# Ten-unit ring of raw expert weights, experts written out, and a gate stage that works from raw rows

## The chip, the cores and the metric

The kernel runs on one core of a Trainium2 chip. TensorE (PE, with its weight loads as PEld), VectorE (DVE), ScalarE (ACT), GpSimd (POOL) and SyncE (SP) work side by side and meet at semaphores. Tensors lie in HBM; transfers into and out of the on-chip memory run on 16 DMA engines, and are issued here from SP's queue, from POOL's (the indirect ones) and from ACT's. The metric is the time of one execution on the device, in microseconds, as the median of several runs.

## The reference

One encoder block over 1024 tokens of width 1024, in float32. The change lies in its second half:

```python
h = rms_norm(x, norm_ffn_g)
x = x + ec_moe(h, w_router, w_e_gate, w_e_up, w_e_down)
gate = sigmoid(rms_norm(x, norm_ple_g) @ w_ple_gate)
x = x + gate * (p @ w_ple_proj)
return rms_norm(x, final_norm_g)

def ec_moe(h, ...):                       # 16 experts, each takes its 128 best tokens
    aff = softmax(h @ w_router); vals, idx = top_k(aff.T, 128)
    xg = h[idx]
    o = (silu(xg @ w_gate) * (xg @ w_up)) @ w_down        # 1024x512, 1024x512, 512x1024 per expert
    return zeros_like(h).at[idx].add(o * vals)
```

## The kernel before

Every matrix product is made in three passes: each operand is split into a high part (rounded by a copy on ACT to the type fp32r) and a low part (operand minus high part, on DVE), and PE adds high times high, low weights times high, and high weights times low. So each weight of an expert passes through ACT once and through DVE once before PE can use it.

The stages follow each other with all engines meeting in between. The last four are:

**The output projection** (up to 694 us of the span), which writes the residual stream `x_acc` and the normalised rows `h_ffn` to HBM.

**Routing and embedding** (`route_and_embed`, 694 to about 748 us). DVE picks the 128 tokens of each expert in 16 rounds. Beside it PE, ACT and DVE compute `ple = p @ w_ple_proj` in eight tiles of 128 tokens, and SP stores them. The stage also begins the experts: SP loads the weights of expert 0 and, one unit per stored tile, of expert 1, and ACT and POOL split expert 0 (its last unit is split by DVE at the end).

**The experts** (`experts`, 748 to about 1079 us). The weights of an expert come as six units of 1 MB: GATE (units 0 and 1), UP (2 and 3), DOWN (4 and 5), each 128 partitions x 2048. There are six raw slots `ex_raw`, six high slots `ex_w_hi` and six low slots `ex_w_lo`, one per unit. `ExpertSlots.load` on SP waits until DVE has split the slot's former content (`lo_ready`), then issues the next load. One turn of expert e on PE is: gate(e), the four transposes of a(e-1) (`a_columns`), up(e), the eight transposes of the gathered rows of e+1 (`columns`), down(e-1). ACT and DVE split, in a turn, UP of e, then DOWN of e-1, then GATE of e+1; between them stand the small steps on `a`, `sil` and `x`. ACT's `scale_out` writes the scaled output `ex_o` at the end of the turn, and POOL adds it to `x_acc` with an indirect DMA that accumulates (`scatter`); another indirect DMA of POOL fetches the rows of a coming expert (`gather`). There is one buffer `ex_o` and one `ex_xg`, so that a scatter must land before the next output is written. The turns of experts 2 to 14 are one hardware loop on each engine. The DOWN weights of expert 15 go into the GATE slots.

**Gate stage** (`embed_and_finish`, built on `project`, about 1081 us to the end). It loads `w_ple_gate` in 16 pieces and splits them, and treats `x_acc` tile by tile: load, sum of squares, `rstd`, scaling by `rstd` and the gain on DVE (`eg_h`), eight transposes on PE, high and low parts, 48 matmuls. Sigmoid, product with `ple`, residual add, and the final norm run one or two tiles behind on ACT and DVE. SP stores.

The wait on which the raw slots turn is this one, in `load`:

```python
if not first:
    engine.wait_ge(self.lo_ready[u], turn)
engine.dma_start(self.view(self.raw, u, chunks), part...).then_inc(self.raw_in[u], 16)
```

## Time and profile before

| what | value |
|---|---|
| median of 3 runs | 1201.62 us (1201.33 to 1202.77) |
| the profiled execution, its own time | 1203.84 us |
| its span in the trace | 1201.7 us |
| mean granted PE clock in the span | 0.932 of full speed |
| PE / PEld busy | 1039.8 / 872.5 us (87% / 73%) |
| DVE / ACT / POOL busy | 736.9 / 709.5 / 229.9 us |
| DMA traffic | 186.94 MB |

The busy shares are means over stages with different limits, so they say little; what matters is the stretch from 694 us to the end, stage by stage. Times inside the trace are in us from the start of the span. A clock of 1.00 is 2.4 GHz, one of 0.50 is 1.2 GHz. "Share" of DMA is the mean busy share of the 16 engines; a little over 1 is full. Ends of matmuls are modelled, so starts are compared.

### The profile page before, as it was taken

How to read it: one execution, taken by the hardware profiler on the slowest of the kernel's cores; microseconds unless marked ns; L12 is line 12 of the kernel's file. 1: busy time of each engine (PE TensorE's matmuls, PEld its weight loads, DVE VectorE, ACT ScalarE, POOL GpSimd, SP SyncE). 2: the span in 40 equal slices, each digit the busy share in tenths (PEclk: the TensorE clock that was granted, in tenths of full speed). 3: DMA queues.
4: the chain of work that ended last, by engine and by line, in shares of the span. 5: the costliest groups of instructions: out<-in, count | busy, mean ns of one | idle time of the engine just before them, and what ended most of it. 6: DMA issues, size and time to landing. Idle time of an engine off the chain costs nothing. (4 is left out here: it accounts for less than half of the span.)

```text
span 1201.7 us, 16410 instructions
## 1 busy us (share of the span) xinstructions
PE 1039.8 (87%) x5483; PEld 872.5 (73%) x5483; DVE 736.9 (61%) x1148; ACT 709.5 (59%) x1219; POOL 229.9 (19%) x592
## 2 busy tenths in 40 slices
PE   7999997478999999975999754799999999946996
PEld 5899996367878788864878643578787787735884
DVE  6355555357676767745434376468888888825554
ACT  7566666257677777745332253367778777726654
POOL 3633432041212021000000054022123222110000
PEclk9999998679999999996999769799999999987998
DMA  8210100200000000008332288379999999929343
GB/s 284 92 32 27 32 10 10 63 1 1 1 1 19 1 17 0 19 17 283 135 129 105 88 322 306 127 238 386 386 377 397 376 391 382 380 53 350 123 148 115
DMA packets 80254, 186.94 MB, mean 156 GB/s; under 512 B 7182, under 2 KB 17433, under 8 KB 80194
## 3 DMA queue, kind: packets, MB, share of 16 engines
q1 hardware_dynamic: 74128, 169.30, 38.1%
q0 software_dynamic: 4608, 16.78, 5.5%
q8 instruction: 33, 0.54, 0.2%
q10 hardware_dynamic: 1458, 0.11, 0.1%
q14 instruction: 27, 0.22, 0.1%
HBM read 156.79 MB, written 31.47 MB: 157 GB/s over the span
## 5 line engine op out<-in xcount | busy, mean ns | idle before, releaser
L2103 DVE TENSOR_TENSOR ex_w_lo<-ex_raw,ex_w_hi 128x2048 fp32r<-128x2048 f32 x90 | 202.6, 2289 | 52.7 <-ACT ex_w_hi L2051 52.7
L2051 ACT ACTIVATE ex_w_hi<-ex_raw 128x2048 fp32r<-128x2048 f32 x90 | 167.9, 1908 | 13.3 <-PE ex_gp L1988 9.2
L1290 ACT ACTIVATE la_pt_hi<-la_turned 128x512 fp32r<-128x512 f32 x128 | 70.8, 596 | 48.8 <-PE la_turned L1172 47.8
L1426 DVE TENSOR_TENSOR la_pt_lo<-la_turned,la_pt_hi 128x512 fp32r<-128x512 f32 x128 | 82.4, 685 | 27.4 <-ACT la_pt_hi L1290 26.8
L1418 DVE TENSOR_REDUCE la_mx<-la_score 128x1 f32<-128x1024 f32 x64 | 77.7, 1214 | 3.9 <-PE la_score L1163 3.9
L1282 ACT ACTIVATE la_probs<-la_score,la_nm 128x1024 f32<-128x1024 f32 x64 | 71.6, 1119 | 8.1 <-DVE la_nm L1420 8.0
L1172 PE MATMUL la_turned<-ident,la_probs 128*128 128x128 f32 x512 | 69.8, 275 | 5.3 <-DVE la_qk_lo L1413 2.9
L1172 PEld LDWEIGHTS la_turned<-ident,la_probs 128*128 128x128 f32 x512 | 58.5, 142 | 17.3 <-DVE la_qk_lo L1413 6.4
L559 PE MATMUL mx_prod<-mx_w_hi,mx_xT_hi 128*128 128x512 f32 (+2 forms) x192 | 69.5, 362 | 0.1
L561 PE MATMUL mx_prod<-mx_w_hi,mx_xT_lo 128*128 128x512 f32 (+2 forms) x192 | 66.2, 345 | 0.0
L560 PE MATMUL mx_prod<-mx_w_lo,mx_xT_hi 128*128 128x512 f32 (+2 forms) x192 | 66.2, 345 | 0.0
L2017 PE MATMUL ex_op<-ex_w_hi,ex_a_hi 128*128 128x512 f32 x128 | 51.3, 400 | 15.3 <-DVE ex_w_lo L2103 13.7
L328 PE MATMUL oq_prod<-oq_w_hi,oq_hT_hi 128*128 128x512 f32 x128 | 53.1, 415 | 5.6 <-DVE oq_w_lo L243 3.3
L1161 PE MATMUL la_score<-la_qk_hi 96*128 96x512 f32 x128 | 56.7, 443 | 1.4 <-DVE la_qk_lo L1413 1.4
L932 DVE TENSOR_TENSOR mx_pt_lo<-mx_colp,mx_pt_hi 128x384 fp32r<-128x384 f32 (+1 forms) x64 | 32.4, 522 | 40.4 <-ACT mx_pt_hi L757 40.4
L1986 PE MATMUL ex_gp<-ex_w_hi,ex_x_hi 128*128 128x512 f32 x128 | 51.8, 405 | 5.7 <-DVE ex_x_lo L2107 5.7
L328 PE MATMUL eg_prod<-eg_w_hi,eg_hT_hi 128*128 128x512 f32 x128 | 51.6, 403 | 3.3 <-DVE eg_w_lo L243 3.3
L742 ACT ACTIVATE mx_s<-mx_s,mx_nm 128x384 f32<-128x384 f32 (+1 forms) x64 | 37.3, 583 | 28.8 <-DVE mx_nm L920 28.8
L1184 PE MATMUL la_otp<-la_pt_hi,la_v 128*128 128x512 f32 x128 | 52.0, 406 | 0.8 <-ACT la_ot L1297 0.8
L329 PE MATMUL oq_prod<-oq_w_lo,oq_hT_hi 128*128 128x512 f32 x128 | 51.8, 405 | 0.0
L330 PE MATMUL oq_prod<-oq_w_hi,oq_hT_lo 128*128 128x512 f32 x128 | 51.7, 404 | 0.0
L1986 PE MATMUL ex_up<-ex_w_hi,ex_x_hi 128*128 128x512 f32 x128 | 51.5, 402 | 0.0
(321 smaller groups left out, 2901.7 us busy)
## 6 DMA issues: line engine op xcount, KB each, us to landing
ex_raw<-in_w_e_gate_dram SPq DMA_DIRECT2D x32, 1024.0 KB, 13.3
ex_raw<-in_w_e_up_dram SPq DMA_DIRECT2D x32, 1024.0 KB, 13.2
ex_raw<-in_w_e_down_dram SPq DMA_DIRECT2D x32, 1024.0 KB, 12.7
mx_rows<-in_x_dram SPq DMA_DIRECT2D x8, 512.0 KB, 3.6
oq_rows<-y SPq DMA_DIRECT2D x8, 512.0 KB, 6.1
oq_w_raw<-in_w_out_dram SPq DMA_DIRECT2D x16, 256.0 KB, 8.5
op_res<-in_x_dram SPq DMA_DIRECT2D x8, 512.0 KB, 4.6
x_acc<-op_xo SPq DMA_DIRECT2D x8, 512.0 KB, 2.8
```

The lines of the kernel that those rows point to most:

```text
L328: pe.matmul(out, x_hi, w_hi[:, k, c:c + n], start=(k == 0), stop=False)
L559: pe.matmul(out, x_hi, w_hi[:, k, c:c + n], start=(k == 0), stop=False)
L560: pe.matmul(out, x_hi, w_lo[:, k, c:c + n], start=False, stop=False)
L561: last = pe.matmul(out, x_lo, w_hi[:, k, c:c + n], start=False, stop=(k == KC - 1))
L1172: done = pe.transpose(bank(u, b, last)[:, c * P:(c + 1) * P], probs[:, u % 2, k * P:(k + 1) * P], ident[:, :])
L1282: act.activation(probs[:, u % 2, :], score[u % 2][:, :], ACT.Exp, bias=nm[:, u:u + 1], scale=SC, accum_out=den[:, u:u + 1]).then_inc(p_rea ...
L1290: act.activation(pt_hi[:, g % 2, 4 * b:4 * b + 4, j * P:(j + 1) * P], bank(u, b, last)[:, :].rearrange("p (k q) -> p k q", k=4), ACT.Copy) ...
L1418: dve.reduce_max(mx[:, u:u + 1], score[u % 2][:, :], AX).then_inc(mx_ready, 1)
L1426: dve.tensor_tensor(here(pt_lo), bank(u, b, last)[:, :].rearrange("p (k q) -> p k q", k=4), view32(here(pt_hi)), ALU.subtract).then_inc(lo ...
L1986: pe.matmul(out[:, :], xh, hi[:, c, :], start=(k == 0), stop=False)
L2051: act.activation(w_hi[:, u, :], raw[:, u, :], ACT.Copy).then_inc(hi_ready[u], 1)
L2103: dve.tensor_tensor(w_lo[:, u, :], raw[:, u, :], view32(w_hi[:, u, :]), ALU.subtract).then_inc(lo_ready[u], 1)
```

## The change

1. **A ring.** The six raw slots become a ring of ten. The order of all loads is a list written at build time (`order`): 96 expert units and then four units of `w_ple_gate`. Load m goes to slot m mod 10 and waits for the split of load m-10. The high and low slots stay six, and now belong to the whole rest of the kernel, since the gate stage uses them.
2. **Routing stage.** SP issues loads 0 to 14 there without waiting for stores. `ple` is stored from ACT's queue. The embedding's weights use ring slot 9 and the high and low slot 5, so that the last unit of expert 0 (DOWN, second half) is split at the start of the experts stage.
3. **The turn.** On ACT and DVE, the first half of UP is split at the end of the turn before, and the first half of DOWN is split ahead of `a_columns`. `scale_out` runs in the next turn, behind UP. The loops are written out; gather and scatter take their token columns and gate values directly (three small POOL copies per expert go away).
4. **Gate weights.** `w_ple_gate` is loaded behind the last expert weights and split, times the gain `norm_ple_g`, into the UP and DOWN slots at the end of the experts stage. SP loads the gain in column form first (`ple_gain`).
5. **Gate stage.** PE transposes the raw rows of `x_acc`; `rstd` enters as the scale of the sigmoid. Rows stay on the chip for the residual add (no second load). The last steps work on halves of 512 columns.

```diff
@@ ExpertSlots
-        self.raw = sb(nc, ctx, "ex_raw", [P, 6, 4 * FF])
+        self.ring = sb(nc, ctx, "ex_raw", [P, self.RING, 4 * FF])          # RING = 10, STARTED = 15
...
+        self.order = [(u, 0, u) for u in self.ALL] + [(u, 1, u) for u in self.GATE] + [(self.UP[0], 1, self.UP[0])]
+        for e in range(1, NE):
+            self.order += [(self.UP[1], e, self.UP[1])]
+            if e >= 2:
+                self.order += [(u, e - 1, u) for u in self.DOWN]
+            if e + 1 < NE:
+                self.order += [(u, e + 1, u) for u in self.GATE] + [(self.UP[0], e + 1, self.UP[0])]
+        self.order += [(u, NE, d) for u, d in zip(self.GATE, self.DOWN)]
+        self.order += [(u, NE, 6 + i) for i, u in enumerate(self.UP)]
+        self.order += [(u, NE - 1, 8 + i) for i, u in enumerate(self.DOWN)]
...
+        if m >= self.RING:
+            before_u, before_turn, _ = self.order[m - self.RING]
+            engine.wait_ge(self.lo_ready[before_u], before_turn + 1)
@@ route_and_embed, sync
-            slots.load(sp, slots.ALL, 0, first=True)
-            for t in range(T):
-                sp.wait_ge(po_ready, 2 * (t + 1))
-                sp.dma_start(ple[t * P:(t + 1) * P, :], po[:, t % 2, :]).then_inc(stored[t % 2], 16)
-                if t >= 2:
-                    slots.load(sp, slots.ALL[t - 2:t - 1], 1)
+            for m in range(slots.RING - 1):
+                slots.load(sp, m)
+            sp.wait_ge(w_lo_ready, 1)
+            slots.load(sp, slots.RING - 1)
+            for m in range(slots.RING, slots.STARTED):
+                slots.load(sp, m)
@@ route_and_embed, scalar
+                act.wait_ge(po_ready, 2 * (t + 1))
+                act.dma_start(ple[t * P:(t + 1) * P, :], po[:, t % 2, :]).then_inc(stored[t % 2], 16)
@@ route_and_embed, vector
-            split_slot(dve, slots.ALL[-1])
@@ experts, sync
-            ... (slots.load by turns, in a loop)
+                sp.dma_start(ple_gain[:, :], norm_ple_g.rearrange("(k p) -> p k", p=P)).then_inc(ple_gain_in, 16)
+            for m in range(slots.STARTED, len(slots.order)):
+                slots.load(sp, m)
@@ experts, gpsimd
-                pool.tensor_copy(take[:, :], tokens[:, bass.ds(e, 1)]).then_inc(take_ready, 1)
...
-                pool.tensor_copy(gate_col[:, :], gates[:, bass.ds(e, 1)])
-                pool.tensor_copy(put[:, :], tokens[:, bass.ds(e, 1)]).then_inc(put_ready, 1)
@@ experts, scalar (vector has the same order of splits)
             def turn(e, first=False, last=False):
-                split(UP, e)
+                split(UP[1:], e)
+                if not first:
+                    scale_out(e - 2, first=(e == 2))
+                    split(DOWN[:1], e - 1)
                 a_columns(e - 1)
                 if not first:
-                    split(DOWN, e - 1)
+                    split(DOWN[1:], e - 1)
                 silu(e)
                 if not last:
                     x_columns(e + 1)
                 split(GATE, e + 1)
-                scale_out(e - 1, first=first)
+                if not last:
+                    split(UP[:1], e + 1)
...
-            with act.Fori(2, NE - 1) as e:
+            for e in range(2, NE - 1):
                 turn(e)
...
             turn(NE - 1, last=True)
+            scale_out(NE - 2)
             a_columns(NE - 1)
+            act.wait_ge(ple_gain_in, 16)
+            next_weights(UP)
             scale_out(NE - 1)
+            next_weights(DOWN)
@@ embed_and_finish, written anew; tensor and the last tile
+            transposes(0)                    # waits for rows_in[0] alone
+            for t in range(T):
+                product(t, 0)
+                if t + 1 < T:
+                    transposes(t + 1)
+                product(t, 1)
...
+            gate(T - 1, 1)                   # scalar
+            act.activation(one[:, 1:2], one[:, 0:1], ACT.Sqrt)
+            final_squares(T - 1, 0)
+            final_squares(T - 1, 1)
+            final_root(T - 1)
...
+            act.activation(xn[:, (T - 1) % 2, half(1)], sg[:, (T - 1) % 2, half(1)], ACT.Copy,
+                           scale=frstd[:, T - 1:T]).then_inc(xn_tail, 1)
```

The order on ACT in a middle turn, before (the loop body, from the split of UP on; `ex_w_hi x2` are the two halves of a matrix, `ISA` and `REGISTER_ALU` belong to the loop):

```order
L2051 ACTIVATE ex_w_hi<-ex_raw 128x2048 x2
L2064 ACTIVATE ex_a_hi<-ex_ap 128x512
L2046 ISA
L2048 REGISTER_ALU
L2051 ACTIVATE ex_w_hi<-ex_raw 128x2048 x2
L2058 REGISTER_ALU
L2060 ACTIVATE ex_sil<-ex_gp 128x512
L2054 REGISTER_ALU
L2055 ACTIVATE ex_x_hi<-ex_xp 128x1024
L2046 ISA
L2051 ACTIVATE ex_w_hi<-ex_raw 128x2048 x2
```

And in the changed kernel, a whole turn from the scaling of an output to the next one:

```order
L2080 ACTIVATE ex_o<-ex_op,gates 128x512 x2
L2060 ACTIVATE ex_w_hi<-ex_raw 128x2048
L2073 ACTIVATE ex_a_hi<-ex_ap 128x512
L2060 ACTIVATE ex_w_hi<-ex_raw 128x2048
L2069 ACTIVATE ex_sil<-ex_gp 128x512
L2064 ACTIVATE ex_x_hi<-ex_xp 128x1024
L2060 ACTIVATE ex_w_hi<-ex_raw 128x2048 x4
```

One split (DOWN, first half) now stands ahead of `ex_a_hi` and one behind it, where both stood behind it; the four in a row are GATE and UP of the next expert.

The end of the experts and the first steps of the gate stage on ACT in the changed kernel, from the splits of the last DOWN weights on (`ple_gain` marks the gate weights):

```order
L2060 ACTIVATE ex_w_hi<-ex_raw 128x2048 x2
L2080 ACTIVATE ex_o<-ex_op,gates 128x512 x2
L2073 ACTIVATE ex_a_hi<-ex_ap 128x512
L2118 ACTIVATE ex_w_hi<-ex_raw,ple_gain 128x1024 x4
L2080 ACTIVATE ex_o<-ex_op,gates 128x512 x2
L2118 ACTIVATE ex_w_hi<-ex_raw,ple_gain 128x1024 x4
L1929 UNCONDITIONAL_BRANCH
L2288 UNCONDITIONAL_BRANCH
L2328 ACT_TABLE_LOAD
L2328 ACTIVATE ef_one<-ef_one 128x1
L2295 ACTIVATE ef_hT_hi<-ef_colp 128x512 x2
```

Eight half-unit activations for the gate weights now stand around the last scaled output, and the gate stage's first large step is the high part of the transposed rows; before, sum of squares and root came first.

The last tile on DVE, before:

```order
L2211 TENSOR_TENSOR ef_sg<-ef_sg,ef_pr 128x1024
L2216 TENSOR_TENSOR ef_xs<-ef_sg,ef_xr 128x1024
L2203 SCALAR_TENSOR_TENSOR ef_xn<-ef_xs,ef_rstd,ef_gain 128x1024
L2220 TENSOR_SCALAR ef_ms<-ef_ss 128x1
L2222 RECIPROCAL ef_inv<-ef_ms 128x1
L2203 SCALAR_TENSOR_TENSOR ef_xn<-ef_xs,ef_rstd,ef_gain 128x1024
```

And in the changed kernel:

```order
L2376 TENSOR_TENSOR ef_sg<-ef_sg,ef_pr 128x512
L2381 TENSOR_TENSOR ef_xs<-ef_sg,ef_rows 128x512
L2376 TENSOR_TENSOR ef_sg<-ef_sg,ef_pr 128x512
L2381 TENSOR_TENSOR ef_xs<-ef_sg,ef_rows 128x512
L2421 TENSOR_TENSOR ef_sg<-ef_xs,ef_gain 128x512
L2422 TENSOR_TENSOR ef_sg<-ef_xs,ef_gain 128x512
L2386 TENSOR_SCALAR ef_fms<-ef_fss 128x1
L2391 RECIPROCAL ef_frstd<-ef_froot 128x1
L2427 TENSOR_SCALAR ef_xn<-ef_sg,ef_frstd 128x512
```

The normalisation of tile 6 no longer stands between the last tile's add and its statistics, and each wide step is cut in two.

## Rows read from the trace of the kernel before

**Rows 1.** Stretches: length, busy of PE, PEld, DVE, ACT, POOL, PE clock, DMA share, GB/s.

```profile
832.02:850.70 18.68, 17.93 (x85) 14.75 (x84) 15.81 (x10) 14.31 (x11) 4.66 (x5) 1.00 1.05 385
...
1080.75:1093.20 12.45, 1.97 (x8) 1.60 (x9) 3.62 (x7) 5.86 (x11) 0.00 (x0) 0.50 0.86 305
1093.20:1189.90 96.70, 96.09 (x440) 79.08 (x440) 53.76 (x75) 57.63 (x89) 0.00 (x0) 0.98 0.50 179
```

**Rows 2.** Timeline of PE, one turn: start, us, what, idle before and releaser.

```profile
832.90 0.39 PE L1986 MATMUL ex_gp<-ex_w_hi,ex_x_hi 128*128 128x512 f32 x1
...
844.28 1.03 PE L1976 MATMUL ex_xp<-ident,ex_xg 128*128 128x128 f32 x8
846.06 0.47 PE L2017 MATMUL ex_op<-ex_w_hi,ex_a_hi 128*128 128x512 f32 x1 [0.75 <-DVE ex_w_lo L2103]
```

**Rows 3.** Timeline of ACT and of DVE in the same turn.

```profile
838.98 0.60 ACT L2064 ACTIVATE ex_a_hi<-ex_ap 128x512 fp32r<-128x512 f32 x1 [1.58 <-PE ex_ap L2000]
839.48 3.71 ACT L2051 ACTIVATE ex_w_hi<-ex_raw 128x2048 fp32r<-128x2048 f32 x2
...
841.42 4.49 DVE L2103 TENSOR_TENSOR ex_w_lo<-ex_raw,ex_w_hi 128x2048 fp32r<-128x2048 f32 x2 [0.70 <-ACT ex_w_hi L2051]
...
848.21 4.49 DVE L2103 TENSOR_TENSOR ex_w_lo<-ex_raw,ex_w_hi 128x2048 fp32r<-128x2048 f32 x2 [0.56 <-ACT ex_w_hi L2051]
```

**Rows 4.** DMA view, GATE loads issued in 832:850, 888:906, 925:943 us: last number landing.

```profile
ex_raw<-in_w_e_gate_dram SPq DMA_DIRECT2D x2, 1024.0 KB, 12.4
...
ex_raw<-in_w_e_gate_dram SPq DMA_DIRECT2D x2, 1024.0 KB, 13.5
...
ex_raw<-in_w_e_gate_dram SPq DMA_DIRECT2D x2, 1024.0 KB, 14.2
```

**Rows 5.** Timeline of SP, GATE loads of two turns, five turns apart.

```profile
925.52 2.56 SPq L1689 DMA_DIRECT2D ex_raw<-in_w_e_gate_dram  x2
...
1020.74 2.55 SPq L1689 DMA_DIRECT2D ex_raw<-in_w_e_gate_dram  x2
```

**Rows 6.** Timeline of PE, first matmul of the turns of experts 2 and 15.

```profile
795.37 0.47 PE L1986 MATMUL ex_gp<-ex_w_hi,ex_x_hi 128*128 128x512 f32 x1
...
1041.06 0.39 PE L1986 MATMUL ex_gp<-ex_w_hi,ex_x_hi 128*128 128x512 f32 x1
```

**Rows 7.** Timeline of POOL, start of the experts; DMA view, a load of 4-byte pieces.

```profile
749.64 1.21 POOL L1944 DMA_INDIRECT ex_xg<-h_ffn,ex_take  x1 [0.93 <-POOL ex_take L1939]
754.15 0.18 POOL L1939 COPY ex_take<-tokens 128x1 uint32<-128x1 uint32 x1 [3.30 <-DMA ex_xg<-h_ffn,ex_take]
...
la_pos_i<-in_positions_dram ACTq DMA_DIRECT2D x1, 4.0 KB, 6.3
```

**Rows 8.** Timelines of POOL and ACT, end of the experts.

```profile
1061.44 1.57 POOL L1955 DMA_INDIRECT x_acc<-ex_o,ex_put  x1 [7.21 <-ACT ex_o L2072]
1067.66 0.18 POOL L1950 COPY ex_gate_col<-gates 128x1 f32<-128x1 f32 x1 [4.65 <-DMA x_acc<-ex_o,ex_put]
...
1070.02 1.57 POOL L1955 DMA_INDIRECT x_acc<-ex_o,ex_put  x1 [2.06 <-ACT ex_o L2072]
...
1067.99 1.26 ACT L2072 ACTIVATE ex_o<-ex_op,ex_gate_col 128x512 f32<-128x512 f32 x2 [6.84 <-POOL ex_put L1951]
```

**Rows 9.** Timelines of ACT, PE and DVE, start of the gate stage.

```profile
1084.04 1.06 ACT L188 ACTIVATE eg_square<-eg_rows 128x1024 bf16<-128x1024 f32 x1 [1.78 <-DMA eg_rows<-x_acc]
...
1088.17 1.97 PE L313 MATMUL eg_colp<-ident,eg_h 128*128 128x128 f32 x8 [20.50 <-DVE eg_h L259]
1093.20 0.77 PE L328 MATMUL eg_prod<-eg_w_hi,eg_hT_hi 128*128 128x512 f32 x1 [3.06 <-DVE eg_w_lo L243]
```

**Rows 10.** Timelines of ACT and DVE, last tile.

```profile
1190.00 0.60 ACT L2186 ACTIVATE ef_sg<-eg_prod 128x512 f32<-128x512 f32 x1 [4.84 <-PE eg_prod L330]
...
1196.25 1.28 DVE L2203 SCALAR_TENSOR_TENSOR ef_xn<-ef_xs,ef_rstd,ef_gain 128x1024 f32<-128x1024 f32 x1 [0.27 <-ACT ef_rstd L2194]
```

**Rows 11.** The page's DMA queues: packets, MB, share; the instruction queues.

```profile
q8 instruction: 33, 0.54, 0.2%
```

427 lines of the change are left out of this document (286 added, 141 removed).

## The prediction

> **What bounds the kernel now.** I read the view of stretches first, stage by stage, then one turn of the experts engine by engine, then the DMA view. In a middle turn PE is busy for 17.93 of 18.68 us at full clock, and at the same time the DMA engines are full, at 385 GB/s [rows 1]. So two limits lie almost on top of each other, and the question is which is the nearer. On PE's timeline the turn has one gap: after the transposes of the next rows (844.28) down waits 0.75 us for the split of its weights [rows 2]. ACT shows why: it stands 1.58 us until the transposes behind gate are done, and only then splits both halves of DOWN, in 3.71 us; DVE follows a half behind and ends at 845.9 [rows 3]. That is an order of work, no lack of throughput.
>
> The DMA side shows in the landing times. A GATE load of three turns takes 12.4, 13.5 and 14.2 us from issue to landing; the first and the second are three turns apart, the second and the third two, so it grows by 0.36 us a turn [rows 4]. Loads are issued in the rhythm of PE, so growth means that the DMA engines need 18.68 + 0.36, or about 19.05 us, for what a turn moves. When the landing time has grown to the time that a slot leaves for it, turns lengthen: the last five are (1020.74 - 925.52) / 5 = 19.04 us long [rows 5]. Both ways give 19.05. From expert 2 to expert 15 the 13 turns took 1041.06 - 795.37 = 245.7 us, 18.90 each [rows 6].
>
> The gate stage is bound by PE once it runs: 96.09 busy of 96.70 us. Ahead of that stand 12.45 us with PE almost idle [rows 1].
>
> **The turn (term 1).** The moved split of DOWN's first half takes the work that ended last off that place. Counted from the start of gate: DOWN's first half is high at about 6.2 us, `a_hi` follows at once, and the second half's low part ends near 11.7, while PE asks for it at 12.4 (its transposes begin at 844.28 - 832.90 = 11.4 and take 1.0) [rows 2, 3]. Next in line is GATE of the next expert: its first low half now begins at 848.21, takes half of 4.49 and ends at 850.5, where gate without the gap would start at 850.9, 0.4 us later [rows 3]. So PE comes to bound the turn, at 18.68 - 0.75 = 17.93 us. `scale_out` comes 4 us later, but down(e-1), which waits for it on PE, is 8 us further on; behind it on ACT stands a split with 3 us to spare. The three POOL copies were nobody's last wait. Thirteen turns give 13 x (18.90 - 17.93) = **-12.6 us**.
>
> **The DMA debt (term 2).** The engines still need 19.05 us per turn and PE now asks every 17.93: a debt of 1.12 us a turn. The ring pays it from its store. Load m is issued when load m-10 is split; the shortest such window is DOWN's first half, issued at 17.6 us into one turn and needed 4.35 into the second next, 2 x 17.93 + 4.35 - 17.6 = 22.6 us. Landing starts near 12 us in the first full turns [rows 4], so 10.6 us of debt fit in, 9.5 turns, and these begin to count with the loads of expert 3 or 4, used a turn or more later. That is 12 turns of running against 9.5 plus the turn of delay: the store is gone about when the experts are. For the last turn or two I put **+0.5 us**; bounds 0, and +5 if the service time is 19.4.
>
> On bandwidth the traces show 385 GB/s kept up through whole turns [rows 1]. The Trainium skill, "DMA: Bandwidth & Descriptors", Specifications, puts the HBM limit of a core at about 358 GB/s. By that figure a turn's 7.34 MB would take an estimated 20.5 us, the ring would be empty after four turns, and the kernel would end near 1203; but turns of 18.7 us could not exist then, so the measured rate decides.
>
> **The start (term 3).** The stage begins when the last store of `ple` has landed, as before. The first gather no longer waits for its copy, 1.1 us (749.64 less the copy's own start). Against it: 15 loads and the stores, some 22 MB from 695 us on at 385 GB/s, keep the engines busy until about 751, and the gain in 4-byte pieces is issued at the same moment; the nearest such load took 6.3 us to land, the gather 4.5 [rows 7]. PE waits for that gather. **+0.3 us**, bounds -1.1 and +4. The late split of expert 0's last unit hides behind the gather (1.9 + 2.3 us against 8 until DVE is needed).
>
> **The end of the experts (term 4).** Last scatter and its predecessor are chained: issue 1061.44, landed by 1067.66, then scaling at 1067.99, last scatter at 1070.02 [rows 8], and the gate stage begins at 1080.75 [rows 1]. The chain keeps its form: the predecessor can start 1.6 us earlier (the wait of down is gone), but its landing now has four gate-weight loads beside it. ACT's first four half-unit steps (about 1 us each) stand ahead of the last scaling, behind which the scatter and then the stage's end wait; they are done when the predecessor lands. The other four, and DVE's eight of 1.28 us, end about when the last scatter does. If that cover fails, each late microsecond counts in full. **-0.4 us**, bounds -2 and +2.
>
> **The head of the gate stage (term 5).** Before: rows landed at 1084.04, then squares, root, gain and scaling until the transposes at 1088.17, high and low parts, the first weights, first product at 1093.20, 12.45 us after the stage's start [rows 1, 9]. After: rows 3.3 us, four transposes at half clock 1.0, high half 0.6, low half 0.65, four hand-overs of about 0.1: 5.9 us. The weights are there. **-6.6 us**. Loads of the other rows have nothing beside them now.
>
> **The product (term 6).** 384 matmuls at 0.2266 us and seven groups of transposes at 0.9 are 93.3 us; the stretch took 96.7, of which about 1.8 is its first 4 us at the low clock (1.2 GHz) and the rest late weights and rows [rows 1]. The low clock stays, perhaps longer, since PE starts sooner. **-1.0 us**, bounds +1 and -1.6.
>
> **The last tile (term 7).** From the sigmoid at 1190.00 to the end of the normalisation at 1196.25 + 1.28 = 1197.53 [rows 10]. Halves: sigmoid 0.6, product and add 1.4, square with its read 0.8, the root's chain 0.9, a half of the output 0.6, hand-overs 0.7: 5.0 us against 7.5. The table load hides under product and add. **-2.4 us**, bounds -3.2 and -1.5.
>
> Sum: -12.6 + 0.5 + 0.3 - 0.4 - 6.6 - 1.0 - 2.4 = -22.2 us. The span of 1201.7 goes to 1179.5; the profiled execution's own time was 1203.84, the median of the runs is 1201.62, and the span happens to equal the median. So I take the difference off the median: **1179.4 us**.
>
> **Rivals.**
> - *The DMA engines bind early.* If loads, gather and scatter cost 19.5 us a turn once they come evenly, the debt is 1.57 a turn and the window full after 7 turns; the remaining 4 or so cost 1.6 us each, +6: 1186. For it: shares of 1.05 leave nothing [rows 1]. Against: both readings of 19.05 agree.
> - *The ring buys nothing*, as the turn stays at 18.9 (another wait comes last, such as GATE's 0.4 us of slack going negative, or the ring starts empty). Only terms 4 to 7 are left: 1192.
> - *It is better than that*: gather lands early, PE loses its 0.2 us of restart behind the gap as well, chains at the ends are shorter: 1174.
> - *Slower: written-out code.* The loop's 13 passes on PE become 12 more bodies of 84 matmuls and 84 weight loads. If q8 is PE's code queue, 33 packets brought 10966 - 2016 instructions [rows 11], and 7 packets come on top, fetched in a stage with full DMA engines. One that is late by 3.2 us stops PE as long; seven of them eat the gain, and from 4 us each the kernel ends at 1207. Against: the product of the gate stage is written out too, began beside full DMA traffic, and kept PE at 96.09 of 96.70 us [rows 1]. The Trainium skill, "Runtime: NRT & Kernel Launch", Instruction fetch mechanics, has the next block fetched while the present one runs, and calls the cost of crossing mostly hidden; by that this rival gives nothing.
>
> **Chances.** Forecast 0.62 (its own range 1176 to 1183), early DMA bound 0.17 (to 1189), better 0.12 (1171 to 1176), no gain from the ring 0.05, slower 0.04. To leave out no more than 2 in 10 the range reaches from 1172 to 1188. Within 0.2% (about what a measurement of this kernel can tell from no change) would need two rivals at once: 0.01. Faster 0.95, slower 0.04.
>
> **What would show it.** Turns 17.9 us apart on PE with no wait ahead of down; landing times that grow by about 1.1 us a turn from 12 to over 20; ACT waiting for a load only in the last two turns; first product 6 us into the gate stage; 5 us from the last matmul to the last output step. Wrong if turns are 18.5 or longer in the middle, if PE stands in gaps that no semaphore explains, or if the gate weights' splits end after the last scatter.

## The result and the profile after

| | before | after |
|---|---|---|
| median | 1202.19 us (1201.33 to 1209.17, 4 runs) | 1191.28 us (1190.23 to 1194.21, 4 runs) |
| ratio, with its 95% interval | | 0.9905 (0.9878 to 0.9933) |
| span of the profiled execution | 1201.7 us | 1192.5 us |
| from the start of the routing stage to that of the gate stage | 386.7 us | 383.0 us |
| from there to the end of the span | 121.0 us | 110.6 us |

The change gives 10.9 us, the prediction said 22.2, and its range (1172 to 1188) doesn't hold the result. The traced execution of the changed kernel took 1194.21 us. The last two rows of the table say where to look: the gate stage gave 10.4 us, routing and experts only 3.7. The rest of the difference between the spans is not the change's: SyncE's first instruction of the routing stage stands at 698.92 us in this trace and at 694.02 in the one of before, and all that lies ahead of it is code that the change doesn't touch. In the traces below it stands anywhere from 690.6 to 697.0, with the old code as with the new, so it belongs to the run, and from here on stages are compared by their length.

The view of stretches of the changed kernel, columns as in [rows 1]: a middle turn of the experts, its last four turns, the head of the gate stage, and its product.

```profile
830.65:848.53 17.88, 17.88 (x87) 14.66 (x85) 15.82 (x9) 14.19 (x12) 4.05 (x2) 1.00 1.04 371
974.57:1052.95 78.38, 71.80 (x336) 58.64 (x333) 64.26 (x38) 57.69 (x44) 12.18 (x7) 1.00 1.04 375
1081.90:1087.57 5.67, 1.97 (x9) 1.58 (x9) 0.78 (x3) 2.61 (x5) 0.00 (x0) 0.50 0.78 270
1087.57:1183.77 96.20, 96.16 (x440) 79.64 (x440) 43.59 (x82) 57.33 (x104) 0.00 (x0) 0.97 0.33 116
```

The middle turn is what was forecast: 17.88 us, PE busy for all of it. PE's timeline shows why; where [rows 2] had 0.75 us of waiting, there is none:

```profile
848.27 1.03 PE L1987 MATMUL ex_xp<-ident,ex_xg 128*128 128x128 f32 x8
849.06 0.48 PE L2028 MATMUL ex_op<-ex_w_hi,ex_a_hi 128*128 128x512 f32 x1
```

But only nine turns are like this, counted from ACT's `ex_sil` of expert 1 (called sil from here on: the step that reads the gate product, once a turn). The next is 18.8 us, and the last four are 78.38 / 4 = 19.6 us. ACT's timeline in one of these (last brackets: idle before, and the releaser):

```profile
995.91 1.90 ACT L2060 ACTIVATE ex_w_hi<-ex_raw 128x2048 fp32r<-128x2048 f32 x1
999.47 1.92 ACT L2060 ACTIVATE ex_w_hi<-ex_raw 128x2048 fp32r<-128x2048 f32 x1 [1.65 <-DMA ex_raw<-in_w_e_gate_dram]
1003.32 1.92 ACT L2060 ACTIVATE ex_w_hi<-ex_raw 128x2048 fp32r<-128x2048 f32 x1 [1.94 <-DMA ex_raw<-in_w_e_up_dram]
1006.02 1.92 ACT L2060 ACTIVATE ex_w_hi<-ex_raw 128x2048 fp32r<-128x2048 f32 x1 [0.78 <-DMA ex_raw<-in_w_e_up_dram]
```

ACT waits for three loads in a row: the ring is empty. The DMA view of a middle turn (830.7 to 848.5 us) and of one four turns later (902.2 to 920 us), which answer to [rows 4]:

```profile
ex_raw<-in_w_e_gate_dram SPq DMA_DIRECT2D x2, 1024.0 KB, 16.3
...
ex_raw<-in_w_e_gate_dram SPq DMA_DIRECT2D x2, 1024.0 KB, 20.3
```

The landing time grows by 1.0 us a turn, but that is no longer the whole delay: SyncE's own issue instructions are held back, so that part of it moves ahead of the issue. One issue took 0.37 us before; a row of two such as [rows 5], 2.56 us, is 0.37 and 0.37 with a wait for a free slot between them. In the changed kernel the two issues of UP from 845.45 us on took 4.22 and 3.85 us, and those from 863.34 on 6.42 and 3.48:

```profile
863.34 9.96 SPq L1715 DMA_DIRECT2D ex_raw<-in_w_e_up_dram  x2
```

The rate is the surprise: 371 to 375 GB/s with the engines as full (1.04) as in [rows 1] (1.05), where it was 385. The end of the experts and the gate stage, on PE and then on ACT:

```profile
1054.71 0.47 PE L2028 MATMUL ex_op<-ex_w_hi,ex_a_hi 128*128 128x512 f32 x1 [1.85 <-DVE ex_w_lo L2135]
...
1085.04 1.97 PE L2264 MATMUL ef_colp<-ident,ef_rows 128*128 128x128 f32 x8 [15.28 <-DMA ef_rows<-x_acc]
1087.57 0.79 PE L2276 MATMUL ef_prod<-ex_w_hi,ef_hT_hi 128*128 128x512 f32 x1 [0.56 <-DVE ef_hT_lo L2363]
```

```profile
1183.77 0.69 ACT L2313 ACTIVATE ef_sg<-ef_prod,ef_rstd 128x512 f32<-128x512 f32 x1 [3.36 <-PE ef_prod L2278]
...
1188.20 0.72 ACT L2355 ACTIVATE ef_xn<-ef_sg,ef_frstd 128x512 f32<-128x512 f32 x1 [0.23 <-DVE ef_frstd L2391]
```

The first product comes 5.67 us after the stage's start (before 12.45 [rows 9]), and the last tile takes 5.15 us from the sigmoid to the end of the normalisation (before 7.53 [rows 10]).

So the question for the experiments is the DMA service time of a turn, that is, the time the full DMA engines need for all that one turn moves: 19.05 us by two readings of the old trace, 19.6 by the new one. Loads, gather and scatter are the same; why do they take 3% longer?

### The profile page after: what moved, and what is told of

It is laid out like the page before. It is cut to its first block and busy times, and to the rows that moved or that the text cites. A ratio compares the mean times of both kernels' runs of the same rounds, so it can differ in the third digit from the quotient of the medians.

```text
span 1192.5 us, 15834 instructions
## 1 busy us (share of the span) xinstructions
PE 1044.4 (88%) x5483; PEld 875.3 (73%) x5483; DVE 732.3 (61%) x1159; ACT 713.5 (60%) x1237; POOL 214.5 (18%) x544
## 5 line engine op out<-in xcount | busy, mean ns | idle before, releaser
L2135 DVE TENSOR_TENSOR ex_w_lo<-ex_raw,ex_w_hi 128x2048 fp32r<-128x2048 f32 x91 | 205.2, 2287 | 43.9 <-ACT ex_w_hi L2060 43.9
L2060 ACT ACTIVATE ex_w_hi<-ex_raw 128x2048 fp32r<-128x2048 f32 x91 | 171.2, 1912 | 40.1 <-DMA ex_raw<-in_w_e_up_dram 15.3
L1970 POOL DMA_INDIRECT x_acc<-ex_o,tokens x16 | 39.3, 2454 | 165.1 <-ACT ex_o L2080 165.1
L2276 PE MATMUL ef_prod<-ex_w_hi,ef_hT_hi 128*128 128x512 f32 x128 | 51.6, 403 | 0.6 <-DVE ef_hT_lo L2363 0.6
```

The lines of the kernel that those rows point to most:

```text
L2060: act.activation(w_hi[:, u, :], slots.raw(u, e), ACT.Copy).then_inc(hi_ready[u], 1)
L2135: dve.tensor_tensor(w_lo[:, u, :], slots.raw(u, e), view32(w_hi[:, u, :]), ALU.subtract).then_inc(lo_ready[u], 1)
L2276: pe.matmul(out_, x_hi, w_hi[:, k, half(b)], start=(k == 0), stop=False)
```

## The experiments

Each table row gives the length from the first instruction of the routing stage to the first of the gate stage ("both stages"), which the drift ahead of them doesn't touch, the 14 turns from the sil of expert 1 to that of expert 15, and the ratio of the times to the kernel before on the same chip. The two lengths are of one traced execution each; for the changed kernel a second one gave the same within 0.1 us (e1), and the old layout three times 386.0 to 386.7 and 263.4 to 264.4 (before, e7, e10).

| run | both stages | 14 turns | ratio (95%) |
|---|---|---|---|
| before | 386.7 | 263.4 | |
| after | 383.0 | 258.1 | 0.9905 (0.988 to 0.993) |
| e1 after again | 382.9 | 258.2 | 0.990 (0.987 to 0.993) |
| e2 six units | 389.7 | 269.7 | 0.996 (0.994 to 0.998) |
| e3 copies | 382.2 | 258.1 | 0.989 (0.986 to 0.992) |
| e5 scaling at the end | 382.8 | 259.7 | 0.989 (0.987 to 0.991) |
| e6 DOWN behind | 384.3 | 261.0 | 0.989 (0.987 to 0.991) |
| e7 before, loops written out | 386.4 | 264.0 | 0.999 (0.998 to 1.000) |
| e9 the same, new order | 389.0 | 267.4 | 1.000 (0.997 to 1.002) |
| e10 the same, buffers swapped | 386.0 | 264.4 | 1.000 (0.998 to 1.002) |
| e13 after, 64 bytes | 381.9 | 257.6 | 0.991 (0.989 to 0.993) |
| e14 before, 32 bytes ahead | 394.9 | 272.2 | 1.008 (1.006 to 1.010) |
| e17 after, 0 bytes ahead | 376.2 | 252.2 | 0.983 (0.980 to 0.986) |
| e4 8 KB pieces | 374.2 | 251.3 | 0.984 (0.981 to 0.987) |
| e12 8 KB pieces, six units | 379.6 | 257.3 | 0.987 (0.983 to 0.992) |

### Is it the run, and is it the ring?

**e1_after_again** is the changed kernel without an edit.

> The changed kernel once more, to see what of its profiled run is its own. In that run the turns of the experts were nine times 17.88 us, then 18.8, then four times 19.6 with ScalarE waiting for loads, at 369 to 375 GB/s per turn (the kernel before kept 385), and the first instruction of the routing stage, in code that the change doesn't touch, came at 698.9 us instead of 694.0. Theory A, the lower rate belongs to the change: again 19.6 us in the last four or five turns, 370 to 375 GB/s, median within 2 us of 1191. Theory B, it is the state of the memory in one run: the last turns come out near 19.05 us at 385 GB/s, starting no earlier than the twelfth, and the time is 1184 to 1187. For the early part: if the 4.9 us belong to the run, the routing stage begins at 694 to 696 here; if they belong to the program, at 698 to 699.

The same nine turns of 17.88, then 18.8, 19.7 and three times 19.6; the routing stage began at 693.4. Theory A for the rate, and the 4.9 us at the start belong to the run. The median, 1187.65 us, is 3.6 below the first one; it comes from another chip, on which the kernel before took 1200.05, and the ratio is the same.

**e2_ring6**

```diff
-    RING = 10
+    RING = 6
```

> The changed kernel with a ring of 6 raw units instead of 10; nothing else. It prices the ring, and it tests whether the lower DMA rate comes from the number of loads that stand in the queue. Theory A (19.6 us per turn is what loads, gather and scatter cost in this order of work, however many are queued): the debt of 1.7 us a turn is met from expert 2 or 3 on, 12 turns at 19.6, so 2 x 17.9 + 12 x 19.6 = 271 us from the sil of expert 1 to that of 15 against 258 now, and a time near 1204. Theory B (queued loads slow the engines down; with six slots the rate is the 385 GB/s of the kernel before): 12 turns at 19.05, 264 us, near 1198. In both SyncE's issue instructions are short (2.5 us) and landing is 12 to 15 us.

Theory A in kind: with six units three turns are 17.9 us, and from then on they are 19.3 to 20.05 us, at 374 GB/s. The 14 turns take 11.5 us more than with ten units (I had said 13). So the ring does what the prediction says of it, and the rate is the same with six and with ten slots. Both stages together grow only by 6.9 us, since the six-unit kernel, with 11 loads ahead instead of 15, reaches the sil of expert 1 4.5 us sooner (below, e11); the time of 1195 us is 9 below the one that Theory A named.

### Is it something in the turn?

**e3_copies**: GpSimd copies the token column first, as before.

```diff
+                pool.tensor_copy(take[:, :], tokens[:, e:e + 1]).then_inc(take_ready, 1)
+                pool.wait_ge(take_ready, e + 1)
...
-                                        bass.IndirectOffsetOnAxis(ap=tokens[:, e:e + 1], axis=0))
+                                        bass.IndirectOffsetOnAxis(ap=take[:, :], axis=0))
```

> The changed kernel, with the token column of each gather and scatter copied by GpSimd into a contiguous tile first, as before the change. In the changed kernel the scatter's instruction takes 2.45 us (before 1.61) and lands after 10.2 us (before 8.6). Theory A, the strided column in the instruction makes the indirect transfers dearer for the DMA engines: the scatter is back at 1.6 and 8.6 us, a turn costs the engines about 19.1, the last turns are 19.1 long, and the time is 1184 to 1186 (the first gather gives 1 us back). Theory B, GpSimd's instruction and the landing are long because the queues are fuller: both stay, the last four turns stay at 19.6, and the time is 1191 to 1193.

Theory B: 258.1 us, last turns 19.6, and the scatters of the middle turns still take 9.0 to 10.9 us to landing.

**e5_scale_end**

```diff
-                    scale_out(e - 2, first=(e == 2))
...
                 split(GATE, e + 1)
+                scale_out(e - 1, first=first)
...
-            scale_out(NE - 2)
```

> The changed kernel with one thing undone: ScalarE scales the output of an expert again at the end of the turn, behind the splits of GATE, as before the change. In the kernel before, a gather ran from 1016.1 us for about 7.3 us and the scatter from 1023.7 us, one behind the other; in the changed kernel the scatter starts at 1004.7 us and the gather at 1010.1 us, so that both are in flight together. Theory A, this overlap is what makes a turn cost the DMA engines 19.6 us instead of 19.05: the last turns shrink to 19.1 us, the scatter lands in 8.6 us instead of 10.2, and the time is 3 to 4 us below the changed kernel's 1187.7 on the same chip. Theory B, the place of the scatter has no part in it: last turns 19.6 us and the time within 1 us of it.

Theory B in the turns: three late ones are 19.7 to 19.8 us, one is 21.4, though the scatters of the middle turns landed in 8.8 to 10.2 us. Gather and scatter in flight together are not the cause.

**e6_down_behind** puts both halves of DOWN behind the columns of `a` again.

```diff
-                    split(DOWN[:1], e - 1)
                 a_columns(e - 1)
                 if not first:
-                    split(DOWN[1:], e - 1)
+                    split(DOWN, e - 1)
```

> The changed kernel with the first half of DOWN split behind the high and low part of `a` again, as before the change: it tests the cause of the wait ahead of down and the size of that term. Theory A (the prediction): TensorE waits 0.7 us for the low half of DOWN again, the early turns go from 17.88 back to 18.6 us; since the DMA engines need 19.6 us a turn, the debt is then 1.0 instead of 1.7 us, the ring lasts to the end, the 14 turns take about 14 x 18.65 = 261 us against 258, and the time rises by 3 us over the changed kernel's. Theory B, another step (the split of UP at the end of the turn before, or the later scaling) took the wait away: early turns stay at 17.9 us and the time stays the same.

Theory A for the mechanism: every turn from the second on is 18.7 us and the wait is back on PE:

```profile
849.01 0.47 PE L2028 MATMUL ex_op<-ex_w_hi,ex_a_hi 128*128 128x512 f32 x1 [0.74 <-DVE ex_w_lo L2134]
```

The turns cost what I expected, 2.8 us over 14, but both stages only 1.4 us, since the end of the experts is 1.3 us shorter than in e1 (no load is late there), and the ratio shows nothing. At 19.6 us of DMA time a turn, a faster PE only waits later.

**e7_before_unrolled** writes the five loops of the experts out in the kernel before.

```diff
-            with pe.Fori(2, NE - 1) as e:
+            for e in range(2, NE - 1):
```

> The kernel before, with the loops of its experts stage written out and nothing else changed. It takes apart the form of the program and its order. Theory A, the written-out form itself makes the loads dearer (addresses that are constants, or instruction fetches beside full DMA engines): the last turns go from 19.07 to 19.6 us, the rate in a turn from 385 to 375 GB/s, and the time rises by up to 5 us. Theory B, the form costs nothing: turns of 18.7 us, then 19.05 to 19.1 at the end, time within 1.5 us of the kernel before. Theory C, loops cost something on GpSimd or SyncE: it is 1 to 3 us faster than before.

Theory B. The written-out form costs nothing that the ratio shows, and earns at most 0.2%.

**e9_before_order** and **e10_before_alloc** start from e7.

```diff
@@ e9, scalar and vector; sync follows the same order
-                split(UP, e)
+                split(UP[1:], e)
+                if not first:
+                    split(DOWN[:1], e - 1)
...
-                    split(DOWN, e - 1)
+                    split(DOWN[1:], e - 1)
...
+                if not last:
+                    split(UP[:1], e + 1)
@@ e10
-        self.raw = sb(nc, ctx, "ex_raw", [P, 6, 4 * FF])
         self.w_hi, self.w_lo = ...
+        self.raw = sb(nc, ctx, "ex_raw", [P, 6, 4 * FF])
```

> The kernel before, loops written out as in run e7_before_unrolled, with the new order of splits alone (first half of UP at the end of the turn before, first half of DOWN ahead of the columns of `a`) and of the loads that follow them; six raw slots, scaling at the turn's end, the old gate stage. It is term 1 without the ring, and it asks again where the dearer turn comes from (e7: 18.7 us with single turns of 19.7, loads at 386 GB/s; run e2_ring6, the changed kernel with six slots: 19.3 to 20.0 us from the fifth turn on, at 373 GB/s). Theory A, the order of splits and loads makes a turn cost 19.6 us of DMA time: 14 turns take 268 to 270 us against 264 in e7, and the time is 4 to 6 us above the kernel before. Theory B, the order is innocent and the cost lies in the memory layout or the rest of the changed kernel: turns of 19.05 us at most, 264 us for 14, and the time equals that of the kernel before.

> The kernel before, loops written out as in run e7_before_unrolled, with the raw slots laid out in the on-chip memory behind the high and low ones instead of ahead of them, as in the changed kernel; the instructions are the same. Theory A, the place of the buffers that the loads write matters: rate in a turn falls from 386 to 373 GB/s and the turns grow to 19.6 us, 6 to 10 us more. Theory B, it doesn't: 385 to 387 GB/s, 14 turns in 264 us, and the time of the kernel before.

e9 fell between its theories: the turns average 19.1 us, so the service time is the old one, but the rise is 3.5 us over e7 (2.6 over both stages), because the turns are uneven. (The traced execution took 1208.3 us against a median of 1203.5 of the ten, so the rise may be less in the others.) The view of stretches shows three of its turns:

```profile
809.07:826.92 17.85, 17.85 (x87) 14.69 (x85) 15.82 (x10) 14.19 (x12) 4.69 (x5) 1.00 1.04 382
863.97:885.33 21.36, 18.80 (x79) 15.36 (x80) 17.33 (x10) 14.15 (x12) 6.67 (x5) 0.92 1.04 386
980.98:998.92 17.94, 17.94 (x87) 14.75 (x85) 15.93 (x10) 14.18 (x11) 4.62 (x5) 1.00 1.04 383
```

In the long one PE ran at a mean clock of 0.92: part of it at 1.2 GHz (matmuls of 0.63 instead of 0.39 us), less than 1 us behind a wait of 3.05 us for late weights. That wait thus cost more than its own length. Without the ring the new order earns nothing (ratio 1.000). e10 is Theory B, 264.4 us.

### What the packets show

The trace also holds a record of each DMA packet. Grouped by size, between about 849 and 1019 us of the span, packets of the queue of loads:

```
                 2 KB: mean ns, share at 84 ns    4 KB: mean ns, share at 159 ns
before               84.8   0.94                      159.1   1.00
e7                   85.0   0.94                      159.5   0.99
e9                   85.2   0.94                      159.4   0.99
e10                  85.0   0.94                      159.6   0.99
after                87.7   0.37                      163.7   0.30
e1                   87.6   0.36                      163.8   0.30
e2, e3, e5, e6    87.4 to 87.6, 0.36 to 0.43     163.5 to 164.0, 0.13 to 0.45
```

All kernels with the old layout are alike, and all with the new one. One thing had escaped every edit so far: `ple_gain`, eight floats per partition, is laid out ahead of all weight buffers. By the build's addresses the buffers start at byte 18432 of each partition before, and at 18464 after; the ring itself, which comes behind the high and low slots, starts at 116768, 32 bytes beyond a multiple of 256. The slow packets are there before the experts begin, too: between 700 and 748 us, in the routing stage, 95% of the 2 KB packets take 84 ns before and 46% after. So they don't come from what the engines do with the shifted tiles in a turn.

**e13_aligned** and **e14_before_shift**

```diff
@@ e13, the changed kernel: 64 bytes instead of 32
-        ple_gain = sb(nc, ctx, "ple_gain", [P, KC])
+        ple_gain = sb(nc, ctx, "ple_gain", [P, 2 * KC])
...
@@ e14, the kernel before
         with Stage(nc) as moe:
+            shift = sb(nc, moe, "shift", [P, 8])
             slots = ExpertSlots(nc, moe, w_e_gate[0], w_e_up[0], w_e_down[0])
```

> The changed kernel with one thing altered: the tile `ple_gain`, which the change puts ahead of all weight buffers in the on-chip memory, is 64 bytes long per partition instead of 32, so that the raw ring and all that follows begins at a multiple of 64 bytes, as in the kernel before (`ident`, `gates`, `tokens` and `halves` ahead of it are multiples of 64). In the trace's packet records a 2 KB packet of a weight load takes 84 ns in every kernel of the old layout (before, e7, e9, e10) and 88 ns over most of a turn in every kernel with `ple_gain` ahead (after, e1, e2, e3, e5, e6), 4 KB packets 159 against 164 ns. Theory A, the misplaced 32 bytes are the cause: packets are back at 84 and 159 ns, a turn's loads run at 385 GB/s, the debt is about 1.15 us a turn as predicted, the turns stay at 17.9 us to the thirteenth or to the end, 14 turns take 251 to 253 us (e1: 258.2), and the time is 5 to 7 us below the changed kernel's, a ratio to before of 0.984 to 0.986. Theory B, the cause lies elsewhere in the changed kernel: 88 ns, last four turns 19.6 us, ratio 0.990.

> The kernel before, with an unused tile of 32 bytes per partition ahead of its weight buffers; no instruction is added or taken away. The reverse of run e13_aligned. Theory A, the 32 bytes matter: 2 KB packets take 88 ns, the rate in a turn falls from 386 to about 373 GB/s, a turn costs the DMA engines 19.5 us, and with six slots the turns grow from 18.7 to 19.5 us once the landing time is used up; 14 turns take 267 to 271 us against 263.4, and the time is 4 to 7 us above the kernel before. Theory B: no difference, within 1.5 us.

e13 went against its Theory A (packets 87.6 and 163.8 ns, last turns 19.6), which took 64 bytes for a cure. e14 bears out that the 32 bytes matter, beyond the expected 4 to 7 us: 8.2 us over both stages, a ratio of 1.008, packets of 87.4 and 163.7 ns. An unused tile of 32 bytes does that. Two of its turns in the view of stretches, and PE ahead of the low clock in the second:

```profile
845.96:864.66 18.70, 17.96 (x87) 14.76 (x85) 15.72 (x10) 14.51 (x11) 4.66 (x5) 1.00 1.04 374
884.69:905.85 21.16, 18.59 (x79) 15.28 (x80) 16.64 (x10) 14.39 (x12) 6.53 (x5) 0.92 1.04 374
```

```profile
887.26 0.77 PE L2017 MATMUL ex_op<-ex_w_hi,ex_a_hi 128*128 128x512 f32 x1 [2.93 <-DVE ex_w_lo L2103]
887.82 0.63 PE L2018 MATMUL ex_op<-ex_w_lo,ex_a_hi 128*128 128x512 f32 x1
```

**e17_gain_behind** gives the changed kernel the old addresses.

```diff
-        ple_gain = sb(nc, ctx, "ple_gain", [P, KC])
@@ experts, after its other tiles
         o = sb(nc, ctx, "ex_o", [P, D])
+        ple_gain = sb(nc, ctx, "ple_gain", [P, KC])
```

> The changed kernel with `ple_gain` moved: it is no longer laid out ahead of the weight buffers but as the last tile of the experts stage, so that the buffers begin at the very address that they have in the kernel before. Run e14_before_shift showed that 32 bytes ahead of them make the packets of the kernel before as slow as those of the changed one (88 ns and 164 ns); run e13_aligned, that 64 bytes are no cure (64 bytes are still 64 off the multiple of 128 at which these buffers begin in the kernel before). Theory A, the address alone is the cause: packets take 84 and 159 ns, 385 GB/s, the debt is 1.15 us a turn, 14 turns take 251 to 253 us (e1 258.2, e13 257.6), and the ratio to before is 0.983 to 0.986. Theory B, the changed kernel has a second cause of its own: packets at 88 ns again and a ratio of 0.990.

Theory A: 2 KB packets 84.7 ns (96% at 84), 4 KB packets 160.6 (90% at 159, the others 173, a value that the old layout shows, too), 98% of the 2 KB packets at 84 in the routing stage, 14 turns in 252.2 us, ratio 0.983. A middle turn, the last turn of full speed, and the last two:

```profile
826.54:844.41 17.87, 17.87 (x87) 14.66 (x85) 15.81 (x9) 14.20 (x12) 4.04 (x2) 1.00 1.04 382
987.34:1005.21 17.87, 17.87 (x87) 14.66 (x85) 14.91 (x10) 14.31 (x12) 2.84 (x2) 1.00 1.03 385
1005.21:1043.05 37.84, 35.83 (x168) 29.12 (x165) 31.52 (x19) 28.88 (x23) 4.68 (x3) 1.00 1.04 386
```

Twelve turns of 17.87, then 18.8 and 19.05: the debt, its rate and the place where it comes due as the prediction had them; only the late turns cost 2.0 us where it had 0.5.

### A better version

**e4_wide**: a partition takes neighbouring rows of the weights, so that a load is one 8 KB piece per partition; the transposes pick columns to match.

```diff
-                         part.rearrange("(k p) n -> p k n", p=P))
+                         part.rearrange("(p k) n -> p k n", p=P))
...
-                    last = pe.transpose(..., xg[:, k * P:(k + 1) * P], ident[:, :])
+                    last = pe.transpose(..., xg[:, (k // 4) * 512 + k % 4:(k // 4 + 1) * 512:4], ident[:, :])
```

> The changed kernel with another mapping of weight rows to partitions: a partition takes 4 neighbouring rows of a gate or up unit (2 of a down unit), so that a load is one contiguous 8 KB piece per partition instead of four of 2 KB (two of 4 KB); the transposes of the activations read every fourth (second) column to match. Same sums, same bytes. Theory A, the engines are bound by the number of packets (2.4 KB on average, 153 packets per us): larger packets raise the rate above 400 GB/s, a turn costs the engines less than 18.4 us, the ring lasts to the end, 14 turns take 251 us instead of 258, and the time is 1183 to 1185. Theory B, they are bound by what the memory gives: rate 370 to 385 GB/s, last turns 19.0 to 19.6, time 1190 to 1193. A cost could come from the strided columns in the transposes: if these take longer than 1.03 us for eight, PE's turn grows by as much, and the nine early turns show it.

Theory A, except for the size of it: 391 to 393 GB/s instead of over 400, and a turn still costs the engines about 18.8 us (UP's landing time grows by 0.8 us a turn) instead of less than 18.4, which ten units cover to the end. All turns are 17.95 us, the strided transposes costing 0.07.

```profile
1007.32:1025.26 17.94, 17.94 (x87) 14.88 (x86) 15.82 (x9) 14.19 (x11) 4.04 (x2) 1.00 1.02 393
```

**e12_wide_ring6** sets RING = 6 in e4.

> The version with 8 KB pieces (run e4_wide) with a ring of 6 raw units: does the ring still earn anything when the DMA engines are faster? In e4_wide the landing time of UP loads grew from 12.4 us (turn at 810 us) to 20.7 us (turn at 989 us), 0.8 us a turn, so that a turn costs the engines about 18.8 us while TensorE asks every 17.95. Theory A (debt and store, as in the prediction): with six units the store is empty after four or five turns, then 18.8 to 19.2 us a turn, 14 turns in about 262 us instead of 251; less 4 us at the start (11 loads ahead instead of 15), 6 to 8 us above e4_wide. Theory B, the landing time grows because more loads are queued, not because the engines are behind: turns stay at 17.95 us, and the time is 4 us below e4_wide.

Theory A in kind: six turns at full speed, then 18.6 to 19.0 us, 257.3 for 14 (I had said 262), and 5.3 us more over both stages. The debt and the ring that pays it hold here too.

**e8_wide_started11** and **e11_wide_gather_first**

```diff
-    STARTED = RING + 5
+    STARTED = 11
@@ e11 only; experts, sync, ahead of the loads
+            sp.wait_ge(gathered, 16)
```

> The version with one contiguous 8 KB piece per partition (run e4_wide, 1180.9 us) and 11 instead of 15 loads issued in the routing stage; the other four are issued when the experts stage has begun. With 6 slots and 11 such loads (run e2_ring6) the first gather came 51.3 us after the start of the routing stage, with 15 loads 55.3 us (narrow pieces) and 58.1 us (wide pieces), since the stage ends when the last store of `ple` has landed behind the loads. Theory A, the loads ahead of the stores hold the end of the stage: gather at 51 to 53 us, the turns stay at 17.95 us, and the time is 1175 to 1177. Theory B, the loads that come later are missed in the first turns: the same gain at the start, but turns 2 to 4 stretch by 1 to 4 us in sum, 1178 to 1181. Theory C, the end of the routing stage hangs on something else: 1181 as before.

> The version with 8 KB pieces and 11 loads in the routing stage (run e8_wide_started11), and SyncE now issues the further loads only when the first gather has landed. In e8 the stage began 6 us earlier, but the first gather then took 9.8 us beside five loads issued with it; in run e2_ring6 it took 4.6 us. Theory A: the first sil comes 75.5 us after the routing stage's first instruction (e8: 80.8), the turns stay at 17.95 us, since 11 units cover expert 1 and part of 2, and the time is 4 to 5 us below e8: a ratio to the kernel before of 0.976 to 0.978. Theory B, the late loads are missed: turns 2 to 4 grow by 2 to 5 us in sum and the ratio is 0.980 again. It also leaves the ring 5 us less of a lead; if the turns then bind on loads at the end (landing time over 22 us), the last one or two are 18.5 us.

e8: 373.6 us, ratio 0.981 (0.979 to 0.982), none of its theories: the first gather was issued 6 us earlier, as Theory A has it, but it fell among the loads issued with it, and the median stayed at 1180.86 us. PE's first transposes in e8, and in e11, after gathers issued at 745.08 and 744.89:

```profile
754.89 1.34 PE L1987 MATMUL ex_xp<-ident,ex_xg 128*128 128x128 f32 x5 [13.87 <-DMA ex_xg<-h_ffn,tokens]
```

```profile
749.49 1.98 PE L1988 MATMUL ex_xp<-ident,ex_xg 128*128 128x128 f32 x8 [8.65 <-DMA ex_xg<-h_ffn,tokens]
```

e11 is its Theory A: 368.8 us for both stages, the first sil 75.7 us after the routing stage's first instruction, median 1177.31, ratio 0.979 (0.976 to 0.983; I had said 0.976 to 0.978). No turn suffers.

**e15_gf_aligned** is e13 with the start of e11, **e16_wide_gf_aligned** is e11 with 64 bytes, **e18_best_128** e11 with 128.

> The changed kernel with the 64-byte tile of run e13_aligned and, at the start of the experts, the order of run e11_wide_gather_first (11 loads in the routing stage, the next ones when the first gather has landed); weight pieces as in the changed kernel. Theory A: the first sil comes 75.5 to 76 us after the routing stage's first instruction instead of 79.9, and the ring has about 4 us less of a lead, so that one or two of the last turns are 18.5 to 19 us; in sum 2 to 4 us below e13_aligned. Theory B, the lead was needed: what the start gains the last turns give back, and the time equals e13_aligned.

> The version of run e11_wide_gather_first (8 KB pieces, 11 loads in the routing stage, the others behind the first gather; ratio to before 0.979) with the 64-byte tile. There TensorE bounds every turn, at 17.95 us. Theory A: 8 KB packets fall from 314 ns to 309, landing times grow by 0.5 instead of 0.8 us a turn, the turns stay as they are, and so does the ratio, 0.978 to 0.980. Theory B, the engines gain nothing from it since long packets hide it: landing times as in e11, same time.

> The version of runs e11 and e16 (8 KB pieces, 11 loads in the routing stage, the others behind the first gather) with `ple_gain` at 128 bytes per partition, so that the weight buffers begin at a multiple of 128 bytes but not where they begin in the kernel before. It asks whether a multiple of 128 is enough, and gives the final time. In the packet records 8 KB packets took 309 ns in 47% of cases and 312 to 321 ns in 35 to 38% with 32 bytes ahead (e4, e11), and 309 ns in 60% with 64 bytes (e16); 324 ns, in 15%, are those beside a gather or scatter. Theory A, multiples of 128 suffice: only 309 and 324 ns are left, as 84 and 98 ns are in the kernel before. Theory B, a larger multiple (256 or more) is needed: the values between stay. TensorE bounds every turn at 17.95 us in either case, so the time is that of e16, a ratio to before of 0.976 to 0.978.

e15: 377.9 us, ratio 0.986 (0.983 to 0.988), 4 us below e13, Theory A in the sum, though its late turns are 18.5, 19.7 and 21.4 us. e16: 368.0 us, median 1172.34, ratio 0.977 (0.974 to 0.979). e18: 368.4 us, median 1177.48, ratio 0.980 (0.978 to 0.983). The stages of e11, e16 and e18 agree within 0.8 us; what differs in their times lies ahead of them. The 8 KB packets at 309 ns were 47% with 32 bytes ahead (e11), 60% with 64 and 72% with 128, and their mean fell only from 314.0 to 313.0 and 312.3 ns; the turns, bound by PE, didn't gain. So in e16 the packets didn't all come down to 309 as its Theory A has it, and e18 is its Theory B: at 128 bytes 13% still lie between 309 and 324. No run has 8 KB pieces at the old addresses, so what they would reach is not shown. The best version is the changed kernel with 8 KB pieces, 11 loads in the routing stage and the rest behind the first gather: 2.0 to 2.3% below the kernel before, the change alone 1.0%.

## Why the prediction was wrong

- **Term 1, the turn (-12.6 us): right in its mechanism, not in its reach.** Turns of 17.88 us against 17.93 forecast, no wait ahead of down; e6 shows that the moved split does it. It held for nine turns from the sil of expert 1 on. The first of them was 17.87 us before, too, so eight of the 13 turns that the term counts gained in full.
- **Term 2, the DMA debt (+0.5 us): the step that failed.** "The engines still need 19.05 us per turn" carried a rate of the old layout over to a new one. It was 19.6, the debt 1.7 us a turn instead of 1.12, and the ring empty three turns sooner than in e17. The late turns cost 7.9 us (258.1 less 14 times 17.87) where the term had 0.5 and its upper bound 5. Terms 1 and 2 gave -5.4 us over the 14 turns in place of -12.1. e17, with the old addresses, gives -11.2. The cause is `ple_gain` ahead of the buffers: e14 adds such an offset to the kernel before, e17 takes it from the changed one, and nothing else changes. The tile is one line of the change, and I counted the cost of its load, not of its place.
- **The same debt at the end.** Term 4 said -0.4; from the sil of expert 15 to the gate stage it was 28.95 us against 28.06, so +0.9. PE waits 1.85 us for the late half of DOWN (row 1054.71 above) and then runs at 1.2 GHz from 1055.5 to 1058.9 us (matmuls of 0.63 us). In e4, whose loads are in time, the same stretch takes 25.6; in e17, whose last two turns are late, it is 29.1. The splits of the gate weights were done, at 1077.9, before the stage's end.
- **Term 3, the start (+0.3):** +0.7 from the routing stage's first instruction to the sil of expert 1. The misgiving about 15 loads ahead of the stores was right and undersized: e11 against e4 shows 5.4 us to be had there.
- **Terms 5 to 7:** -6.8 (forecast -6.6); -0.6 from the first product to the last tile's sigmoid (-1.0); -2.4 (-2.4); and 0.6 us less behind the last step, which no term had.
- **Rivals.** "The DMA engines bind early" (19.5 us a turn, 1186) is the mechanism that came true, with a chance of 0.17 where both readings of 19.05 seemed to speak against it; both were of the same layout, so they were one piece of evidence. It had no cause for the 19.5 beyond full engines, and the median of 1191.28 lies 5 us above its time. Written-out code as a cost is refuted by e7 (ratio 0.999), whose queue q8 has 41 packets for 33 [rows 11], as the changed kernel's has:

```profile
q8 instruction: 41, 0.67, 0.2%
```

The parts add up: +0.7 - 5.4 + 0.9 - 6.8 - 0.6 - 2.4 - 0.6 = -14.2 us, plus the 4.9 us that the run lost ahead of the routing stage, -9.3 against the -9.2 between the spans. So 8 of the 11 us between forecast and median are in these stages, 6.7 of them in terms 1 and 2; the other 3 lie outside them and belong to the runs. With e17's addresses the ratio of 0.983 makes 1181.2 of the 1201.62 us, against a forecast of 1179.4.

## What to carry to other kernels

Where DMA engines and an engine for compute are both within a few per cent of the limit, a deeper buffer only puts off the bill: work out by how much the transfers fall behind per turn and how much the buffer holds, and treat the service time as a property of the exact transfers, their addresses on the chip included. Put small tiles behind large buffers, not ahead of them, and look at the packet times when a rate changes that nothing should have changed. What is issued with or ahead of a transfer that somebody waits for (a first gather, a last store) is part of its price.

## What was unexpected of the hardware

- **32 bytes of offset cost about 3% of the load rate** (385 GB/s in a turn before, 374 in e14). 2 KB packets: 84 ns in 94% of cases and a mean of 84.8 with the buffers at byte 18432, a mean of 87.4 to 87.7 with 32 or 64 bytes more; 4 KB: a mean of 159 against 164 ns. The Trainium skill, "DMA: Bandwidth & Descriptors", How a descriptor splits into AXI transactions, says that a descriptor which doesn't start at a multiple of 256 bytes has a first transaction that starts at the boundary below it; for 2 KB that is, by an estimate from this rule, nine transactions instead of eight. The traces agree as far as with 32, 64 and 128 bytes part of the packets take longer than the 84, 159 or 309 ns of the fastest. They don't show that 256 is the step that counts: every address that was fast in a run (18432, and 116736 for the raw slots in e10 and e17) is a multiple of 2048, too. Nor do they show why the slow packets vanish for about 3 us behind the landing of each scatter, as they do in e1, e2 and e5, or why only part of the packets is slow; the mechanism stays open.
- **Large pieces help less than their number suggests.** A third of the packets (8 KB instead of 2 and 4) brought 393 GB/s for 371 to 375, both with 32 bytes of offset; four of 2 KB at 84 ns are 336, one of 8 KB is 309 ns.
- **A late wait costs twice.** Behind a wait of 2.93 us for weights PE's matmuls took 0.63 us instead of 0.39 for some microseconds (1.2 instead of 2.4 GHz), and the turn 21.2 us instead of the 19.5 that the loads asked for (e14). In the last turns of the changed kernel the waits were 1.6 us, and the clock stayed at 2.4 GHz.
